# Two levels of the chunk products as column tiles of 64 and 32

### What is the reference?

```python
b = jnp.cumsum(gc, axis=1)
diff = b[:, :, None] - b[:, None, :]
decay = jnp.exp(jnp.where(causal, diff, -jnp.inf))
a = jnp.einsum('btshk,bshk->bhts', qc[:, :, None] * decay, kc)
o = (jnp.einsum('bhts,bshv->bthv', a, vc)
     + jnp.einsum('bthk,bhkv->bthv', qc * jnp.exp(b), s))
```

### Which lines change?

Level 0 is taken as one matmul of 64 key columns by 64 query columns, level 1 as two matmuls of 32 by 32, placed at columns 0 and 64 of the array; the other levels and the diagonal are as before. `p_ps` is set to zero once, since parts of levels 0 and 1 are no longer written, and GpSimd and VectorE wait for this memset too.

```diff
--- before.py
+++ after.py
@@ -347,7 +347,11 @@
                     pe.wait_ge(qT_ready, j + 1)
                 if not (isinstance(j, int) and HGH * j + h < 1):
                     pe.wait_ge(masked_ready, HGH * j + h)
-                for l in range(LEVELS):
+                nc.tensor.matmul(p_ps[0:64, 0, 64:], k_at[:, 0, h, 0:64], q_at[:, 0, h, 64:], start=True, stop=True)
+                for a in (0, 64):
+                    nc.tensor.matmul(p_ps[a:a + 32, 1, a + 32:a + 64], k_at[:, 1, h, a:a + 32], q_at[:, 1, h, a + 32:a + 64],
+                                     start=True, stop=True, tile_position=(0, a))
+                for l in range(2, LEVELS):
                     nc.tensor.matmul(p_ps[:, l, :], k_at[:, l, h, :], q_at[:, l, h, :], start=True, stop=True)
                 nc.tensor.matmul(p_ps[:, LEVELS, :], k_at[:, LEVELS - 1, h, :], qT[:, h, :], start=True, stop=True)\
                   .then_inc(p_done, 1)
@@ -586,7 +590,7 @@
 
             nc.gpsimd.memset(ones[:], 1.0)
             nc.gpsimd.memset(k_at[:], 0.0).then_inc(setup_done, 1)
-            pool.wait_ge(setup_done, 3)
+            pool.wait_ge(setup_done, 4)
             turns(pool, body)
 
         @block.vector
@@ -809,6 +813,7 @@
             nc.vector.memset(state[:], 0.0).then_inc(setup_done, 1)
             nc.vector.memset(hnT[:], 0.0).then_inc(hnT_stored, 16)
             nc.vector.memset(q_at[:], 0.0)
+            nc.vector.memset(p_ps[:], 0.0).then_inc(setup_done, 1)
             dve.wait_ge(consts_in, 32)
             drain_x(0, 0, 0)
             drain_x(0, 0, 1)
@@ -816,7 +821,7 @@
             norm_end(0, 0)
             dve.wait_ge(consts_in, 16 * 7)
             nc.vector.tensor_copy(pair_masks[:], masked[:]).then_inc(setup_done, 1)
-            dve.wait_ge(setup_done, 3)
+            dve.wait_ge(setup_done, 4)
             lower_bound()
             lower_bound_end()
             turns(dve, body)
```

### What does the profiler show before the change?

How to read it: one execution, slowest core, us unless ns; L and a number is a source line. 1 busy time by engine, 2 the same in 40 slices (tenths; PEclk the granted TensorE clock), 3 DMA queues, 4 the chain that set the end, 5 groups by cost and what they waited for, 6 DMA issues and landing times. The chain is left out here.

```text
span 2960.1 us, 47840 instructions
## 1 busy us (share of the span) xinstructions
PE 2747.5 (93%) x17665; PEld 1470.8 (50%) x17665; DVE 1978.6 (67%) x4067; ACT 834.9 (28%) x1765; POOL 393.6 (13%) x532
## 2 busy tenths in 40 slices
PE   8999999999999899997899959999999999999950
PEld 4555555555555488884455424444444444444420
DVE  5777677766777566665987467566566566656649
ACT  2222222222222255562543212222222222222122
POOL 1121111211112004341000000000000000000025
PEclk9999999999999899898999979999999999999975
DMA  8322332223322266547564449999999999999968
GB/s 307 133 82 82 113 120 93 81 81 117 118 91 81 83 187 201 159 140 234 175 219 172 189 157 409 411 407 417 411 408 412 415 411 411 412 411 409 407 238 350
DMA packets 192263, 722.00 MB, mean 244 GB/s; under 512 B 63008, under 2 KB 99888, under 8 KB 166576
## 3 DMA queue, kind: packets, MB, share of 16 engines
q1 hardware_dynamic: 161152, 610.19, 53.7%
q0 software_dynamic: 23568, 85.34, 8.4%
q10 hardware_dynamic: 7456, 25.37, 2.3%
HBM read 616.48 MB, written 171.47 MB: 266 GB/s over the span
## 5 line engine op out<-in xcount | busy, mean ns | idle before, releaser
L386 PE MATMUL z_ps<-w_in,xT 128*128 128x512 f32 x1792 | 790.0, 594 | 2.3 <-DMA w_in<-in_w_in_dram 2.3
L386 PEld LDWEIGHTS z_ps<-w_in,xT 128*128 128x128 f32 x1792 | 333.5, 191 | 379.0 <-issue 379.0
L2049 PE MATMUL a_ps<-w_gate,xT 128*64 128x512 f32 x1024 | 456.0, 598 | 3.4 <-DVE hidden L2149 2.8
L2049 PE MATMUL a_ps<-w_up,xT 128*64 128x512 f32 x1024 | 456.1, 599 | 0.0
L2133 DVE COPY hiddenT<-h_ps 128x384 f32<-128x384 f32 x64 | 35.7, 558 | 375.5 <-PE h_ps L2067 375.5
L2049 PEld LDWEIGHTS a_ps<-w_gate,xT 128*64 128x64 f32 x1024 | 135.7, 137 | 286.9 <-issue 285.9
L1409 PE MATMUL o_ps<-w_out,catT 128*128 128x512 f32 x544 | 249.8, 614 | 13.5 <-DMA catT<-scratch_catT 6.7
L2077 PE MATMUL ya_ps<-w_down,hiddenT 128*64 128x512 f32 x1024 | 235.4, 602 | 1.3 <-ACT y L2006 1.3
L2058 PE MATMUL b_ps<-w_up,xT 128*32 128x256 f32 x2048 | 233.4, 381 | 0.0
L2058 PE MATMUL b_ps<-w_gate,xT 128*32 128x256 f32 x2048 | 233.4, 380 | 0.0
L2145 DVE RECIPROCAL sig_a<-sig_a 64x512 f32<-64x512 f32 x64 | 214.1, 3345 | 2.2
(11 more groups left out here) (370 smaller groups left out, 4120.4 us busy)
## 6 DMA issues: line engine op xcount, KB each, us to landing
w_gate<-in_w_expert_gate_dram SPq DMA_DIRECT2D x64, 2048.0 KB, 9.0
w_up<-in_w_expert_up_dram SPq DMA_DIRECT2D x64, 2048.0 KB, 15.0
w_down<-in_w_expert_down_dram SPq DMA_DIRECT2D x64, 2048.0 KB, 15.9
scratch_y_slots<-y ACTq DMA_DIRECT2D x64, 384.0 KB, 10.5
scratch_y_slots<-blank POOLq DMA_DIRECT2D x6, 2688.0 KB, 15.0
w_in<-in_w_in_dram SPq DMA_DIRECT2D x7, 2048.0 KB, 17.9
scratch_att<-att_rows SPq DMA_DIRECT2D x48, 264.0 KB, 2.2
parts<-scratch_att SPq DMA_DIRECT2D x16, 792.0 KB, 5.6
```

What stands on the lines that cost most here:

```text
L386: last = nc.tensor.matmul(z_ps[(u + g) % 2][:], xT[:, u, t, :], w_in[:, t, Z_COLUMN[g]:Z_COLUMN[g] + 512], start=(t == 0), stop=(t == KT - 1))
L2049: last = nc.tensor.matmul(a_ps[k * WIDE:(k + 1) * WIDE, :], xT[:, u, c, 0:WIDE], w[:, u, c, :], start=(c == 0), stop=(c == KT - 1))
```

### How fast was the old version?

| | before |
|---|---|
| median of the runs | 2956.31 us |
| the profiled execution, its time | 2961.93 us |
| its span | 2960.1 us |
| TensorE busy over the span | 2747.5 us (93%) |
| VectorE busy over the span | 1978.6 us (67%) |
| first stage | about 0 to 1014 us |
| TensorE busy in 200 to 264 us | 64.00 of 64 us, granted clock 1.00 |
| VectorE busy in 200 to 264 us | 45.04 of 64 us |
| DMA share in 0 to 60 us and 200 to 264 us | 0.90 and 0.30 |

### What did the forecast say?

TensorE was taken to bound the projection stage: about 0.26 us saved and 0.44 us plus issue added per head, net about 0.2 us over 64 heads, 13 us slower: 2969 us, 8 in 10 between 2955 and 2980.

### What happened to the run time?

Run time stayed within half a per cent, up by 0.32%.

The kernel got slightly slower: 2963.78 us (median of 7 runs, 2961.40 to 2968.78) against 2953.52 us (7 runs of the kernel before beside them), ratio 1.0032, 95% interval 1.0018 to 1.0045, which is 5 to 13 us more.

A forecast was written before the change was run, and what follows sets the result against it.

The forecast's parts named there:

- TensorE bounds the stage: Projection stage: TensorE is busy for all 64.00 us of the stretch, so stream gained or lost goes straight into the time.
- VectorE's slack of 19 us per 64 us: Projection stage: VectorE was taken to have some 19 us of slack in the 64.00 us stretch.
- Two wide levels cost 0.45 us per head: Levels 0 and 1: 0.45 us per head; cut to 2 x 0.055 and some 0.08 us, removing about 0.26 us.
- with a little more for issue: Changes of tile shape: a small unquantified addition for issue, on top of 0.44 us per head.
- Each change shows 0.10 us at least: Three shape changes per head: each exposes nearly a whole weight load, 0.137, 0.110 and 0.191 us, together 0.44 us.
- The strongest way to the other side: Column-group tiles: next loads overlap, shape changes cost nothing, 64 x 0.26 us come off, 2940 us; chance of faster 0.12.
- The memset of `p_ps` costs nothing: Start of the kernel: the added memset of about 1 us sits where DMA sets the pace.
- About 0.2 us: Projection stage: the forecast net loss per head, over 64 heads, giving 13 us slower.
- a part of the first heads hidden: Start of the kernel: a few of the 64 heads were expected to have their loss hidden there.

### Why was the prediction right?

The direction was right and the size nearly: 13 us slower were forecast, the runs give 5 to 13 us (ratio 1.0032, interval 1.0018 to 1.0045), and the first stage alone ends 11.5 us later in the trace (its last transposes start at 1025.22 us instead of 1013.69 us).

**The main cause** is that each change of tile shape on TensorE has a price: the next weight load is not pulled ahead behind the running matmul, and the passes around the change come later. The changed kernel changes shape three times per head (128 to 64, 64 to 32, 32 to 128 weight columns), and the three cost more than the smaller products save. The number that shows it: with the same products in an order that has four changes of shape, the stage ended 24.9 us later than before instead of 11.5 us, and the kernel took 1.0089 (1.0054 to 1.0124) of the time of before. That the small passes are slow by themselves is ruled out by this order, and by a kernel with only the widest level as a tile: two small passes per head instead of six, and the stage ended 14.2 us later.

Point by point:

- *TensorE bounds the stage, so its stream goes straight into the time.* Right. It is busy for 64.00 us of 64 in the same stretch before and after. The stretch from one projection's start to the next, around one head's product, grew from 9.98 to 10.17 us, and in its shorter kind from 9.10 to 9.30 us; 64 heads at 0.19 us are 12.2 us, and the stage shows 11.5 us. VectorE's slack of 19 us per 64 us held.
- *Two wide levels cost 0.45 us per head; cut down, they move for 0.11 and 0.08 us.* Right in the sum. What the cut products take is seen mostly together with the changes of shape; in the kernel with both levels in tiles of 64 two neighbouring passes came 0.06 us apart, near the 0.055 us taken. One head of the changed kernel, with a few hundredths of rounding: 0.10 us before level 0 starts, 0.25 us until level 1 starts, 0.19 us until the first full pass, and 0.11 us more than their pace for the full passes that follow. Together 0.65 us in place of 0.45 us. The forecast had 0.19 us of moving and 0.44 us of changes, 0.63 us, "with a little more for issue".
- *Each change shows 0.10 us at least, and costs nearly a whole weight load, 0.137, 0.110 and 0.191 us.* Right as a sum of 0.44 us, not one by one. If the moving is taken at the forecast 0.11 and 0.08 us, the figures above leave 0.10, 0.14 and 0.22 us for the three changes, an estimate. That each of them costs is shown: when a 128-column product was put alone between two tile shapes, its two passes took 0.41 us instead of 0.22 us; with both levels in one shape of 64 columns, and so two changes instead of three, a head lost 0.09 us instead of 0.19 us, although level 1 then loaded twice the weight columns. That the price is the load of the new weights, and not another wait of the same size, is argued: the rows show when a load starts, not what it waited for.
- *The strongest way to the other side: loads of the next tile overlap across shapes.* They don't. In the changed kernel the load of the first 64-column tile starts at 307.79 us, with its own matmul at 307.80; a projection's load comes about 0.43 us ahead of its matmul. Within one shape the tiles do overlap, and that was the part of the argument that held: in the kernel with both levels in tiles of 64, two passes of level 1 started ahead of level 0's second, the first of them 0.02 us after level 0.
- *The memset of `p_ps` costs nothing.* Right: a kernel with the memset and its wait, but with full weight tiles and no change of shape, took 0.9995 (0.9979 to 1.0011) of the time of before.

The Trainium skill, "TensorEngine Tiling (Array Packing)", Key Properties, says that changing the tiling mode, and not merely the tile, drains TensorE. The trace agrees as far as it goes: a gap of 0.10 us where the shape goes from 128 to 64 columns, and 0.02 us between tiles of one shape. Whether the array really empties can't be seen here, since the ends of matmuls are modelled; that the load isn't pulled ahead is seen.

Moving fewer columns does not help by itself, because they were not the limit. With all 128 weight columns kept and only 64 query columns moved in both levels, the loads still started every 0.11 us, and from the widest level to the diagonal it was 1.56 us, as with 128 moved. That leaves the narrower weights as what makes a small tile fast, and narrower weights are what needs another shape; this is argued from the rows, no run tried narrow weights with 128 columns moved. The Trainium skill, "TensorE: Matmul & The Clock Gate", LDWEIGHTS, has the load's time grow with the columns of the weights. The trace agrees in the direction: the loads here last 0.191, 0.137 and 0.110 us for 128, 64 and 32 columns, so they grow less than in proportion.

What was off is the size of the loss. "About 0.2 us" and 64 heads made 13 us; the trace has 0.19 us per head, and a part of the first heads hidden as was said: the first group of `hn` transposes started 0.3 us later (113.60 and 113.88 us), behind five heads, and the other 59 heads at 0.19 us are the 11.2 us that make it 11.5 us at the end of the stage.

The medians are 10 us apart. In the profiled executions the attention stage behind, from its first to its last product, took 317 us before and 311 us after. That the change caused this isn't shown: this stretch took 316 us with no change of shape at all, 318 us with both levels in tiles of 64, and 312 us both with level 0 alone as a tile and with four changes of shape. Why the six executions fall into two groups stays open.

Runs with the same granted clock, averaged over the whole run, can be compared without this. At 0.964 five runs of the kernel before took 2951.3 us in the mean and five of the changed kernel, from an earlier series, 2963.7 us; two with level 0 alone as a tile took 2965.3 us and two with four changes of shape 2977.1 us. That is 12, 14 and 26 us over before, where the stage ends 11.5, 14.2 and 24.9 us later. At 0.962 four runs with both levels in tiles of 64 were 6 us over seven of before, and the stage ends 6.0 us later. At the same clock, then, the loss of the whole kernel is about that of the first stage, and the medians of the changed kernel and of the one before, 10 us apart, hide a little of it.

### What carries over to other kernels?

A smaller tile pays only if what it saves is more than the changes of shape around it: here a head saved about 0.26 us of moving and loading, by the estimate above of 0.19 us for what took 0.45 us, and paid about 0.46 us for three changes, an estimate too. With the widest level alone as a tile it was worse still (the stage ended 14.2 us later than before instead of 11.5 us): there was less to save, and two changes to pay. Put the products of one shape together, many in a row, before the shape changes, and choose one shape for neighbours even if it loads some zeros. Before cutting the moved side of a 128-column f32 product below 128, look whether the weight load already sets the pace.

### What did the runs show of the hardware that was not expected?

Tiles of the same shape in the two halves of the array overlap, even when they belong to different products. With the two widest levels both in tiles of 64 columns, two passes of the second level started from 306.69 us on, between the first level's passes at 306.67 and 306.78 us. The profile doesn't name positions; that these were the tile in the other half is inferred, since the tile in the same half needs the columns in use. The six passes and the gap behind them took 0.35 us, less than four full passes (0.45 us); the 0.10 us ahead of them and the 0.11 us that the full passes behind them lost come on top.

The clock in the stage behind differs from run to run in a way that hides small gains. The two windows of attention, before and then after, from their views of windows (the columns are named in the first line):

```profile
core 0: us, PE busy (x) PEld busy (x) DVE busy (x) ACT busy (x) POOL busy (x), PEclk, DMA share, GB/s
1025.60:1344.00 318.40, 307.74 (x2568) 268.70 (x2568) 205.34 (x939) 186.07 (x459) 87.36 (x96) 0.94 0.58 172
```

```profile
1037.40:1349.80 312.40, 301.38 (x2568) 263.65 (x2568) 205.37 (x939) 186.07 (x459) 87.32 (x96) 0.97 0.60 176
```

The same 2568 passes took 318 us at a granted clock of 0.94 and 312 us at 0.97 of the full 2.4 GHz. Most of the difference is one stretch at 1.2 GHz: read in windows of 4 us, the clock was 0.50 from about 1176 to 1200 us before, and at that level for only some 7 us from about 1189 us after. These 6 us are as much as half of the effect under study, so the stage's own end in the trace, or whole runs at the same granted clock, was the better measure of it.
